# Turned outputs, centred values, and the next keys' projection in one block of the state phase

**Profile.** The page is one execution under the profiler, slowest core; times in us unless marked ns, Lnnn a source line. Parts: engine busy times, 40 slices in busy tenths (PEclk is TensorE's granted clock), DMA queues, the critical chain, the costliest instruction groups (busy, mean ns, idle before and its releaser), DMA issues.

```text
span 932.0 us, 18317 instructions
## 1 busy us (share of the span) xinstructions
PE 920.8 (99%) x7008; PEld 818.6 (88%) x7008; DVE 681.7 (73%) x1294; ACT 501.8 (54%) x818; POOL 101.4 (11%) x75
## 2 busy tenths in 40 slices
PE   9999999999999999999999999999999999999998
PEld 7789889798879888888899999999998888888887
DVE  7877877778466756666687888889879666666665
ACT  4563544544244545444457776767777445445442
POOL 0211000000012000000041133213222000000000
PEclk9999999999799999999999999999999999999999
DMA  9311213203407676667369545554654256676661
GB/s 298 132 60 46 91 60 105 92 1 107 145 1 202 178 223 178 185 193 217 104 206 292 152 132 163 148 155 139 171 159 114 71 162 186 192 203 195 188 180 45
DMA packets 195241, 136.71 MB, mean 147 GB/s; under 512 B 7390, under 2 KB 186078, under 8 KB 195180
## 3 DMA queue, kind: packets, MB, share of 16 engines
q1 hardware_dynamic: 194748, 135.13, 49.3%
q10 hardware_dynamic: 432, 0.72, 0.3%
HBM read 134.78 MB, written 1.05 MB: 146 GB/s over the span
## 4 chain that ended last, share of the span: by engine, by line
PE 94%; DVE 3%; issue 2%; ACT 1%; POOL 0%; POOLq 0%; DVEq 0%
PE bank L496 52%; PE wide L496 37%; DVE work L1505 1%; PE wide L1029 1%; PE wide L1052 1%; PE bank L1029 1%; PE bank L1052 1%; DVE x L1505 0%; POOL gsm L2123 0%; PE wide L653 0%; PE wide L741 0%; PE wide L787 0%; PE bank L519 0%; ACT work L1111 0%; PE bank L596 0%
## 5 line engine op out<-in xcount | busy, mean ns | idle before, releaser
L496 PE MATMUL bank<-wpj,hkq 128*128 128x384 f32 x1152 | 215.5, 340 | 1.5 <-ACT Vs L1111 0.4
L496 PEld LDWEIGHTS bank<-wpj,hkq 128*128 128x128 f32 x1152 | 197.5, 188 | 6.1 <-issue 4.2
L496 PE MATMUL wide<-hsp,wsp 128*128 128x256 f32 (+2 forms) x1120 | 196.0, 329 | 1.6 <-DVE hsp L1505 1.6
L496 PEld LDWEIGHTS wide<-hsp,wsp 128*128 128x128 f32 x1120 | 172.4, 190 | 24.3 <-DVE hsp L1505 2.4
L1505 DVE TENSOR_TENSOR wsp<-ring,wsp 128x1024 fp32r<-128x1024 f32 (+1 forms) x88 | 150.6, 1752 | 4.2 <-ACT wsp L1111 4.2
L1111 ACT ACTIVATE wsp<-ring 128x1024 fp32r<-128x1024 f32 (+1 forms) x88 | 130.3, 1484 | 26.5 <-DMA ring<-in_f_w_gu 15.6
L2123 POOL TENSOR_TENSOR gsm<-gsm,mhalf 128x6 f32<-128x6 f32 (+1 forms) x40 | 74.3, 1876 | 317.4 <-DVE gsm L2041 174.0
L1111 ACT ACTIVATE rows<-wide 128x256 f32<-128x256 f32 x66 | 25.4, 384 | 145.7 <-PE wide L496 145.7
L496 PE MATMUL bank<-wsp,asp 128*128 128x512 f32 x396 | 98.1, 392 | 0.0
L1505 DVE TENSOR_TENSOR wpj<-ring,wpj 128x1536 fp32r<-128x1536 f32 x48 | 84.1, 1753 | 17.0 <-ACT wpj L1111 17.0
L496 PEld LDWEIGHTS bank<-wsp,asp 128*128 128x128 f32 x396 | 71.8, 189 | 13.1
(11 more groups left out here) (295 smaller groups left out, 1333.4 us busy)
## 6 DMA issues: line engine op xcount, KB each, us to landing
ring<-in_f_w_gu SPq DMA_DIRECT2D x88, 512.0 KB, 6.0
ring<-in_w_kv SPq DMA_DIRECT2D x96, 256.0 KB, 3.5
ring<-in_f_w_down SPq DMA_DIRECT2D x44, 512.0 KB, 3.7
ring<-in_b_w_q SPq DMA_DIRECT2D x48, 256.0 KB, 3.4
wmix<-in_a_w_k SPq DMA_DIRECT2D x4, 1024.0 KB, 5.2
wmix<-in_a_w_r SPq DMA_DIRECT2D x4, 1024.0 KB, 5.6
wmix<-in_a_w_v SPq DMA_DIRECT2D x4, 1024.0 KB, 5.3
wmix<-in_a_w_o SPq DMA_DIRECT2D x4, 1024.0 KB, 5.0
```

What stands on the lines that cost most here:

```text
L496: return pe.matmul(o, a, b, start=start, stop=stop)
```

**Timings so far.**

| what | us |
|---|---|
| time before, median of 3 runs (929.19 to 930.19) | 929.25 |
| the profiled execution: its own time | 934.33 |
| its span | 932.0 |
| TensorE busy in the span | 920.8 (99%) |
| VectorE, ScalarE, GpSimd busy | 681.7, 501.8, 101.4 |
| from one group to the next in the trace (each begins the next receptances' projection: 204.31 and 147.06) | 57.25 |
| stretch 190.80 to 203.30, the state phase of the third group: TensorE busy | 12.47 of 12.50 |
| stretch 203.30 to 222.00, the start of the last group: TensorE busy | 18.70 of 18.70 |
| stretch 244.00 to 248.20, the last group: granted clock | 0.54 |
| stretch 248.20 to 254.30, the last group: granted clock | 0.50 |
| stretch 254.30 to 262.70, the last group: granted clock | 0.98 |
| the last chunk's output done, its norm begins on VectorE | 262.95 |
| first matmul of the feed-forward block; first one of the second row tile | 272.78; 279.33 |

**Task.**

```python
def step(state, inp):
    r_t, w_t, k_t, v_t, a_t, b_t = inp
    sa = jnp.einsum('bhij,bhj->bhi', state, a_t)
    state = (state * w_t[:, :, None, :] + sa[..., None] * b_t[:, :, None, :]
             + v_t[..., None] * k_t[:, :, None, :])
    return state, jnp.einsum('bhij,bhj->bhi', state, r_t)
...
o = wkv7_scan(rh, decay, kh, vh, -kk, kk * ah)
mean = jnp.mean(o, axis=-1, keepdims=True)
var = jnp.mean(jnp.square(o - mean), axis=-1, keepdims=True)
o = (o - mean) * lax.rsqrt(var + LNX_EPS)
o = o.reshape(Bn, Sn, Dn) * lnx_g.astype(f32) + lnx_b.astype(f32)
bonus = jnp.sum(rh * kh * r_k.astype(f32), axis=-1, keepdims=True) * vh
y = (o + bonus.reshape(Bn, Sn, Dn)) * g.astype(f32)
return y.astype(x.dtype) @ w_o, v_first
```

**Patch.**

- A constant matrix `centre` (the identity less the head means) takes the identity's place where the values are turned, so that the values are centred as they are turned, by matmuls in place of transposes.
- The outputs of both chunks are computed with channels on partitions (`heads_out`): each matmul has 64 columns of weights and goes to one half of the partitions, with 128 moving columns, the two halves in turn.
- ScalarE squares them straight from PSUM, VectorE gates them (`gate_heads`), TensorE sums the squares (`output_squares`), and the inverse roots are spread over the head's columns by ScalarE (`spread_roots`) and turned in the output's place. Reductions, means and the centring on VectorE go.
- In the state phase all of `next_keys` 1 to 3 stand in one block after chunk 1's `z1`; the last group keeps two of four `keep_clock` fills.
- After the last group, the roots of chunk 0 are turned, and its product begins, after chunk 1's output.

```diff
     out["halves"] = (p // HD == f // HD).astype(np.float32)
+    out["centre"] = out["ident"] - out["halves"] / HD
     strict, incl = (p < f), (p <= f)
...
-        ident, halves = C("ident"), C("halves")
+        ident, halves, cent = C("ident"), C("halves"), C("centre")
...
         on = cg.take(512, "p (c n i) -> p c n i", c=2, n=2)
+        oc_nt = oc.rearrange("p (n t) -> p n t", n=2)
         yT = cg.take(512, "p (n t) -> p n t", n=2)
...
-                pe.wait_ge(S("dve_on"), it * 2 + (chunks[-1] - 1))
+                pe.wait_ge(S("act_ors"), it + (chunks[-1] if it == NGRP else 0))
                 for n in range(2):
...
                 m.then_inc(S("pe_on"), 1)
+
+            def output_squares(it, c, b):
+
+                pe.wait_ge(S("act_osq"), it * 2 + (c - 1))
+                for n in range(2):
+                    m = mm(bank[b][:, 8 + 4 * c + 2 * n:10 + 4 * c + 2 * n], osq[:, c * T + n * P:c * T + (n + 1) * P], halves[:, 0:P:HD])
+                return m
...
                         project_parts(7, 1, kw_hi, (xk_hi, xk_lo), "pe_k", [v])
-                    else:
-                        keep_clock((4, 4, 4, 3)[v], 7)
+                    elif v in (0, 2):
+                        keep_clock(4, (7, 1)[v // 2])
...
                     pe.wait_ge(S("act_sq"), it + 1)
+                    if behind:
+                        pe.wait_ge(S("dve_oc"), it * 2)
+                        for c in range(2):
+                            output_squares(it, c, 3)
                     for i in range(4):
...
                     project_parts(4, 0, rw_hi, (xr_hi, xr_lo), "pe_r", (0, 1, 2))
-                    turn_output(it)
                     sums_of_squares()
...
                     turn_norms()
-                    values(range(early - 1, 4))
+                    values([early - 1])
                     pe.wait_ge(S("act_sa"), it + 1)
+                    turn_output(it, b=1)
+                    values(range(early, 4))
                 pe.wait_ge(S("dve_scaled"), it + 1)
...
                             for n in range(2):
-                                m = pe.transpose(bank[6][:, (2 * c + n) * P:(2 * c + n + 1) * P],
-                                                 vT[:, n * T + c * P:n * T + (c + 1) * P], ident)
+                                m = mm(bank[6][:, (2 * c + n) * P:(2 * c + n + 1) * P], vT[:, n * T + c * P:n * T + (c + 1) * P], cent)
                         m.then_inc(S("pe_tv"), 1)
...
                 m.then_inc(S("pe_uu"), 1)
-                next_keys(1)
+                def heads_out(b, c, first, weights, moving, last):
+
+                    for n in range(2):
+                        for h, hh in enumerate(BLK):
+                            m = mm(bank[b][hh, n * P:(n + 1) * P], weights(n, hh), moving(n, 2 * n + h), first and n == 0, last and n == 1)
+                    return m
+
+                for n in range(2):
+                    mm(bank[2][:, n * P:(n + 1) * P], kPn[:, n, :], Vn[:, 0, n, :], n == 0, False)
+                pe.wait_ge(S("act_U"), it * 2 + 2)
+                heads_out(3, 0, True, lambda n, hh: Vn[:, 0, n, hh], lambda n, u: M[:, u, 3, :], False)
                 pe.wait_ge(S("act_uu"), it * 2 + 1)
                 for n in range(2):
-                    mm(bank[2][:, n * P:(n + 1) * P], kPn[:, n, :], Vn[:, 0, n, :], True, False)
-                    m = mm(bank[2][:, n * P:(n + 1) * P], bPn[:, n, :], UUs[:, 0, n, :], False, True)
+                    m = mm(bank[2][:, n * P:(n + 1) * P], bPn[:, n, :], UUs[:, 0, n, :], False, n == 1)
                 m.then_inc(S("pe_S"), 1)
+                heads_out(3, 0, False, lambda n, hh: UUs[:, 0, n, hh], lambda n, u: M[:, u, 1, :], True).then_inc(S("pe_o"), 1)
+
+                pe.wait_ge(S("pool_M"), it * 2 + 2)
                 for u in range(4):
-                    hh = slice((u % 2) * HD, (u % 2 + 1) * HD)
-                    mm(hcols(bank[3], u), M[:, u, 3, :], Vn[:, 0, u // 2, hh], True, False)
-                    m = mm(hcols(bank[3], u), M[:, u, 1, :], UUs[:, 0, u // 2, hh], False, True)
-                m.then_inc(S("pe_o"), 1)
-
+                    mm(hcols(bank[4], u), M[:, 4 + u, 2, :], Vn[:, 1, u // 2, (u % 2) * HD:(u % 2 + 1) * HD], u == 0, False)
                 pe.wait_ge(S("dve_S"), it + 1)
-                pe.wait_ge(S("pool_M"), it * 2 + 2)
                 for n in range(2):
-                    mm(bank[4][:, n * P:(n + 1) * P], ar[:, n, 1, 0, :], St[:, n, :], True, False)
-                    for h in range(2):
-                        u = 2 * n + h
-                        m = mm(hcols(bank[4], u), M[:, 4 + u, 2, :], Vn[:, 1, n, h * HD:(h + 1) * HD], False, h == 1)
+                    m = mm(bank[4][:, n * P:(n + 1) * P], ar[:, n, 1, 0, :], St[:, n, :], False, n == 1)
                 m.then_inc(S("pe_z1"), 1)
-                next_keys(2)
+                if not ahead:
+                    output_squares(NGRP, 0, 7).then_inc(S("pe_ss"), 1)
+                for v in range(1, 4):
+                    next_keys(v)
                 pe.wait_ge(S("act_z"), it * 2 + 2)
...
                 m.then_inc(S("pe_uu"), 1)
-                next_keys(3)
-                if not ahead:
-                    turn_output(NGRP, [0])
+                heads_out(6, 1, True, lambda n, hh: St[:, n, hh], lambda n, u: ar[:, n, 1, 1, :], False)
+                heads_out(6, 1, False, lambda n, hh: Vn[:, 1, n, hh], lambda n, u: M[:, 4 + u, 3, :], False)
                 pe.wait_ge(S("act_uu"), it * 2 + 2)
-                for n in range(2):
-                    mm(bank[6][:, n * P:(n + 1) * P], ar[:, n, 1, 1, :], St[:, n, :], True, False)
-                    for h in range(2):
-                        u = 2 * n + h
-                        hh = slice(h * HD, (h + 1) * HD)
-                        o = hcols(bank[6], u)
-                        mm(o, M[:, 4 + u, 3, :], Vn[:, 1, n, hh], False, False)
-                        m = mm(o, M[:, 4 + u, 1, :], UUs[:, 1, n, hh], False, h == 1)
-                m.then_inc(S("pe_o"), 1)
+                heads_out(6, 1, False, lambda n, hh: UUs[:, 1, n, hh], lambda n, u: M[:, 4 + u, 1, :], True).then_inc(S("pe_o"), 1)
...
-            product_o(NGRP, [0])
-            keep_clock(1, 4)
+            turn_output(NGRP, [0])
+            keep_clock(2, 4)
+            output_squares(NGRP, 1, 7).then_inc(S("pe_ss"), 1)
+            product_o(NGRP, [0], 0, [0])
+            pe.wait_ge(S("dve_oc"), NGRP * 2 - 1)
             turn_output(NGRP, [1], 3)
-            keep_clock(6, 4)
+            product_o(NGRP, [0], 0, [1])
+            keep_clock(2, 4)
             product_o(NGRP, [1], 1, [0])
...
             def square_output(it, c):
-                act.wait_ge(S("dve_oc"), it * 2 + (c - 1))
-                A(osq[:, c * T:(c + 1) * T], oc[:, c * T:(c + 1) * T], ACT.Square).then_inc(S("act_osq"), 1)
+                act.wait_ge(S("pe_o"), it * 2 + (c - 1))
+                A(osq[:, c * T:(c + 1) * T], bank[(3, 6)[c]][:, 0:T], ACT.Square).then_inc(S("act_osq"), 1)
+
+            def spread_roots(it, c=0, n=8):
+                act.wait_ge(S("pool_ors"), it + c)
+                A(on.rearrange("p c n i -> p (c n i)")[:, c * T:c * T + n * HD].rearrange("p (u i) -> p u i", u=n),
+                  gsm[:, 40 + 4 * c:40 + 4 * c + n].rearrange("p (u o) -> p u o", o=1).broadcast_to([P, n, HD]), ACT.Copy).then_inc(S("act_ors"), 1)
...
                     decays()
+                    spread_roots(it)
                 else:
...
                 for c in range(2):
-                    if c == 1 and not ahead:
-                        square_output(NGRP, 0)
                     if c == 1:
+                        square_output(it + 1, 0)
                         act.wait_ge(S("pe_z1"), it + 1)
...
                     A(small[:, 63:64], onec[:, 0:1], ACT.Sigmoid)
-                    square_output(it + 1, 0)
...
             square_output(NGRP, 1)
+            spread_roots(NGRP, 0, 4)
+            spread_roots(NGRP, 1, 4)
...
-            def norm_output(it, c, meanwhile=None, squaring=None):
...
+            def gate_heads(it, c):
+
                 dve.wait_ge(S("act_osq"), it * 2 + (c - 1))
-                step(dve.tensor_reduce(st[3], osq[:, cut].rearrange("p (u i) -> p u i", u=4), AX.X, ALU.add))
-                dve.tensor_scalar(st[4], st[3], 1.0 / HD, LNX_EPS, ALU.mult, ALU.add).then_inc(S("dve_var"), 1)
-                if meanwhile:
-                    meanwhile()
-                dve.wait_ge(S("pool_ors"), it * 2 + (c - 1))
-                tt(on[:, c, :, :].rearrange("p n (h i) -> p (n h) i", h=2), occ, wide_[1], ALU.mult).then_inc(S("dve_on"), 1)
-
-            def gate_turned(it):
...
-                step(m)
+                    m = stt(oc_nt[:, n, c * P:(c + 1) * P], bank[(3, 6)[c]][:, n * P:(n + 1) * P], pl[:, n, 0:1],
+                            gT[:, n * T + c * P:n * T + (c + 1) * P], ALU.mult, ALU.mult)
+                m.then_inc(S("dve_oc"), 1)
+
```

(63 more changed lines are left out.)

**After the run.** Run time stayed within half a per cent, up by 0.26%.

The changed kernel takes 932.34 us (median of 20 runs, 930.30 to 934.89) against 929.03 us for the kernel before (20 runs beside them, 928.04 to 934.17). The ratio is 1.0026, with a 95% interval of 1.0016 to 1.0036: about 0.3% slower, clear of noise.

The account below looks back on a forecast made before the run. TensorE was taken to bound the kernel, so its records were counted: first three groups +1.5 us, last group about -1.9, feed-forward block +3, in sum about +2.6 us, giving 932.0 us, range 926.0 to 936.5.

Parts of the forecast that it names:

- TensorE bounds the kernel there: State phase and all behind it: TensorE busy 12.47 of 12.50 us, so its records count and VectorE's relief is off the path.
- The turned outputs run at half the price, 1.8 us a group: Both chunks' outputs in the state phase: matmuls with 64 weight columns at half price, saving 1.8 us a group.
- The state is ready sooner, and TensorE waits some 0.8 us for it: State phase, gathered keys: VectorE, held by two low parts, delivers the state late; TensorE waits some 0.8 us in three groups.
- The first three groups +1.5 us: First three groups: outputs -1.8, wait +0.8, centring +0.45, squares +1.05 us each, together +1.5 us.
- The last group -1.9 us: Last group: wins about 1.8 us by outputs and 1 by fewer fills, loses 0.45 and 0.5: about -1.9 us.
- the fills left out: Last group: fewer clock-keeping fills on TensorE win 1 us.
- The late product costs 3 us: Behind the last group: chunk 0's product waits for its roots, starting some 3.5 us late; feed-forward block loses 3 us.
- The norm of chunk 1: Behind the last group: chunk 1's norm becomes about 1 us shorter.
- the way to the other side: Last group's half clock not lost again, VectorE's relief hides the wait: about 926 us; faster by over 0.2% had chance 0.27.

**Why the prediction was right, and where its terms were off.**

The forecast was 932.0 us with 926.0 to 936.5, slower being likeliest; 932.34 us was measured, 0.3% slower.

The main cause of the measured outcome: what the change saves on TensorE it gives back, with 2.1 us of span (1.8 of device time) on top at full clock, mostly in two places that are on the path. The records added for centring and for the sums of squares cost 1.34 us in every group that has both (in the last group, from its start to the end of the six levels in which its chunk matrices are inverted, 40.26 us before, 203.24 to 243.50, and 41.60 after, 202.69 to 244.29), and the last product starts 3.2 us after the last output instead of right behind it, which puts the feed-forward block's second row tile 3.3 us further from the last output. With the roots of chunk 0 turned and its last product started earlier again, the time was 930.5 us (span at full clock 1.5 less than the changed kernel's 928.9); with transposes in place of the centring matmuls 930.4 (1.7 less); without the sums of squares in the groups 929.6 (1.8 less). The gathering of the next keys, the part named in the change, is not the cause: with the keys spread again, all else as changed, the kernel took 931.8 us, and a group 57.65 instead of 57.86 us.

The remaining 1.5 us of the 3.3 between the medians lie in the granted clock: ten of the changed kernel's twenty executions ran at a mean below 1.0, and they lift its median from 930.8 to 932.34.

Point by point:

- "TensorE bounds the kernel there": right for the groups. Four transposes for four matmuls of two records took 0.47 us off a group, and leaving out the eight records of squares 0.90 us, with nothing taking their place. One wait of TensorE for VectorE went away, 0.75 us at the first boundary (a group of 58.00 us became 57.85, where the next one went from 57.24 to 57.86): before, the turned output had waited there once for the norm, and the trace gives 0.44 us of it as that wait. The forecast had not counted it. Whether VectorE's lighter load or the later place of the turn took it away was not tested.
- "The turned outputs run at half the price, 1.8 us a group": the mechanism was right, the size was off. Their records took 0.07 us each, not 0.06, and the four records of the state between two blocks of them 0.64 us (193.07 to 193.71) against 0.47 for four like them alone. By the records' times about 1.3 us were saved (40 in 2.8 us where 36 took about 4.1), and by the length of the whole phase, below, about 1.1.
- "The state is ready sooner, and TensorE waits some 0.8 us for it": the wait is there, and it is 0.24 us. TensorE reached it at 195.27, as the records in front of it took longer than forecast. This term was mis-sized threefold, and it largely offsets the error of the one above: from its first product to its last output the third group's state phase went from 12.48 to 11.79 us, -0.7 where -1.0 was forecast.
- "The first three groups +1.5 us": the same boundaries read in the two traces give about -0.2 for the first group, -0.15 and +0.62 for the next two, and 0.87 for the squares at the start of the last (1.34 less centring's 0.47): +1.1. For the first group, 61.81 us before and 60.13 after, 1.5 us are allowed for the half clock that the trace before has from 70 us: its records from 70.05 to 75.59 took 5.54 us, and the same ones of the next group, 129.53 to 133.57, took 4.04.
- "The last group -1.9 us": both traces of the kernel before have half clock there, so this can only be estimated. From the end of the inversion's levels to the last output the trace before has 19.42 us (243.50 to 262.92) and the trace after 12.61 (244.29 to 256.90). The records from 244.00 to 254.55 took 10.55 us at half clock; the same or like ones elsewhere in the two traces add up to about 6.2 at full clock. That leaves 15.1 against 12.6 us, -2.5, and -2.0 with centring; -2.3 and -1.9 were forecast. The total was right, partly by luck: the fills left out are 14 records at 0.12 us, about 1.7 us where 1 was put, and chunk 0's turn (0.44 us) left the phase too, while the turned outputs saved less than the 1.8.
- "The late product costs 3 us": +3.3 us measured, and 2.0 of them came back behind the last output when the product was moved forward. The norm of chunk 1 was to be about 1 us shorter, and was not: from the last output to the normed output took 3.77 us before (262.92 to 266.69), and from the last output to the spread roots 3.85 after (256.90 to 260.75).
- The forecast took the profiled execution as the usual one. It was not: eight of 65 executions of the kernel before lose some 5 us at half clock, and the others do not. The sum was made of full-clock prices, so that did not spoil it, but the way to the other side, about 926 us if the half clock goes away, was a misreading: the 929.03 us of before hardly contain it.
- The forecast had no term for the clock of the other executions, the 1.5 us above. Two traces caught a lower clock at this end of the kernel, that of the kernel with the keys spread and that of the one without the groups' squares: each time the clock fell to about half in the last product, behind some 3.2 us in which TensorE had work for 1.23, and the product's first half took 3.43 and 3.47 us instead of 1.99. That this idling causes it is argued and not shown: with those waits filled, five of twelve executions were still below 1.0. Nor is it sure that the changed kernel meets a lower clock more often: ten of twenty executions against 22 of 65 can be chance, though the five kernels derived from it lie alike, 28 of 54.

So the forecast ended 0.3 us from the measured median by errors that offset one another. Its sum, +2.6 us, is for full clock, where the terms as read above add up to about +2.4 (+1.1, -2.0, +3.3) and the medians show 2.1 of span and 1.8 of device time; the first three groups were too dear by 0.4 us, the end too cheap by 0.3, and the 1.5 us of the clock were left out. That the number came out so close was luck; that TensorE's added records and the late product outweigh the savings was foreseen.

**What to carry to other kernels.**

Where one engine is on the path all the time, moving another engine's work onto it is paid in full: count the records added against those saved before the elegance of the new form, and ask whether the relieved engine was ever waited for. Moving work between waits changes nothing but the waits that are then left bare: the gathering cost 0.2 us a group here. At the last iteration nothing hides a chain of small steps, so the product that used to run beside it must not be put behind it. And look at the clock of the profiled execution against that of the other runs before reading a time off its trace; compare executions of like clock.

**What the runs showed of the hardware.**

- Matmuls with 64 columns of weights and 128 moving columns that alternate between the two halves of the output partitions took 0.07 us a record (42 in 3.1 us), those with full weights and 64 or 128 moving columns 0.11 to 0.12. The Trainium skill, in TensorEngine Tiling (Array Packing), Overview, gives up to twice the speed for a dimension of at most 64; the trace after shows about 1.5 to 1.6 times at 128 moving columns, and the trace before 2.0 times at 256 (32 records in 3.7 us against 64 in 15.2).
- Four full-weight records between two such blocks took 0.64 us instead of 0.47. The Trainium skill, in TensorEngine Tiling (Array Packing), Key Properties, says that a change of tiling mode drains TensorE; the trace agrees in sign, but no run here isolates it.
- The kernel's executions fall into levels. The granted clock fell to about half (0.52) from 244.0 to 254.3 us in two profiled executions of the kernel before, and to 0.51 in the same stretch in one of a changed kernel, right behind a stretch at 1.00 in which TensorE was busy with small matmuls almost without a break; in the changed kernel's trace the same stretch reads 1.00, and of the kernel before 43 of 65 executions kept a mean clock of 1.0. In two traces of changed kernels it fell to about half in the product behind a stretch of 3.2 us in which TensorE had work for 1.23. Which of them an execution becomes was not explained by any edit tried here.
